# Value turns taken ahead of weight parts, low parts kept in place, earlier key stores and an eight-largest routing in a one-core trunk layer

**Profile.** How to read it: one execution, slowest core, us unless ns; L and a number is a source line. 1 busy time by engine, 2 the same in 40 slices (tenths; PEclk the granted TensorE clock), 3 DMA queues, 4 the chain that set the end, 5 groups by cost and what they waited for, 6 DMA issues and landing times.

```text
span 999.8 us, 14160 instructions
## 1 busy us (share of the span) xinstructions
PE 914.5 (91%) x5649; PEld 605.8 (61%) x5661; DVE 414.0 (41%) x889; ACT 275.9 (28%) x455; POOL 297.9 (30%) x251
## 2 busy tenths in 40 slices
PE   3899999999999999999989999999998989888985
PEld 1589999987999988997633434434433334333431
DVE  3401167436642257578853333323332232222327
ACT  1563544344576488351420000000000000000110
POOL 7255655450434353750101111111111111111204
PEclk9999999999999999999999999999999999999998
DMA  9977055456767754496798999999999999999992
GB/s 351 269 189 151 4 123 130 85 132 216 231 175 245 168 195 138 138 343 252 274 422 331 428 423 426 426 423 425 427 424 427 425 427 425 426 426 425 426 362 94
DMA packets 58491, 295.63 MB, mean 296 GB/s; under 512 B 7593, under 2 KB 9265, under 8 KB 44554
## 3 DMA queue, kind: packets, MB, share of 16 engines
q1 hardware_dynamic: 47512, 277.41, 75.1%
q10 hardware_dynamic: 4914, 9.28, 2.6%
q0 software_dynamic: 6016, 8.26, 2.4%
HBM read 291.55 MB, written 14.70 MB: 306 GB/s over the span
## 4 chain that ended last, share of the span: by engine, by line
PE 55%; DMA 30%; DVE 8%; ACT 3%; issue 3%; SPq 0%; ACTq 0%; POOLq 0%
DMA ring<-in_w_exp_up 19%; PE bank L1575 15%; PE bank L1181 7%; PE bank L1598 7%; PE bank L1183 6%; PE bank L1182 6%; DMA ring<-in_w_in 5%; DMA ring<-in_w_cond 2%; DMA expert_inputs<-hf 1%; DMA ring<-in_w_branch_a 1%; PE bank L1565 1%; DVE hf L2147 1%; PE bank L1587 1%; ACT hf L1026 1%; PE bank L1114 1%
## 5 line engine op out<-in xcount | busy, mean ns | idle before, releaser
L1575 PE MATMUL bank<-ring,hf 128*64 128x512 f32 x992 | 222.2, 600 | 14.8 <-DMA ring<-in_w_exp_up 14.7
L624 POOL TENSOR_TENSOR w_lo<-ring,w_hi 128x1024 fp32r<-128x1024 f32 x72 | 177.3, 2472 | 183.8 <-ACT w_hi L834 183.7
L1181 PE MATMUL bank<-h_hi,w_hi 128*128 128x320 f32 x568 | 179.9, 317 | 3.4 <-ACT vb L783 1.9
L1183 PE MATMUL bank<-h_hi,w_lo 128*128 128x320 f32 x568 | 175.5, 309 | 0.0
L1575 PEld LDWEIGHTS bank<-ring,hf 128*64 128x64 f32 x992 | 78.7, 138 | 155.4 <-issue 155.4
L1026 ACT ACTIVATE hf<-bank 64x512 f32<-64x512 f32 x31 | 18.2, 588 | 429.2 <-PE bank L1575 429.2
L1598 PE MATMUL bank<-ring,he 128*64 128x512 f32 x512 | 130.8, 658 | 0.6 <-DVE he L2151 0.5
L1182 PE MATMUL bank<-h_lo,w_hi 128*128 128x320 f32 x376 | 116.1, 309 | 0.0
L1181 PEld LDWEIGHTS bank<-h_hi,w_hi 128*128 128x128 f32 x568 | 106.7, 188 | 8.7 <-ACT vb L783 2.3
L1183 PEld LDWEIGHTS bank<-h_hi,w_lo 128*128 128x128 f32 x568 | 106.6, 188 | 0.0
L2147 DVE TENSOR_TENSOR hf<-hf,bank 64x512 f32<-64x512 f32 x31 | 21.4, 690 | 200.3 <-ACT hf L1026 200.3
(11 more groups left out here) (423 smaller groups left out, 1274.8 us busy)
## 6 DMA issues: line engine op xcount, KB each, us to landing
ring<-in_w_exp_down SPq DMA_DIRECT2D x32, 2048.0 KB, 30.4
ring<-in_w_exp_gate SPq DMA_DIRECT2D x31, 2048.0 KB, 28.1
ring<-in_w_exp_up SPq DMA_DIRECT2D x31, 2048.0 KB, 32.1
ring<-in_w_in SPq DMA_DIRECT2D x14, 2048.0 KB, 13.8
cond_slot<-in_w_cond SPq DMA_DIRECT2D x8, 2048.0 KB, 8.1
ring<-in_w_cond SPq DMA_DIRECT2D x3, 2048.0 KB, 17.3
extra<-in_w_in SPq DMA_DIRECT2D x2, 2048.0 KB, 22.3
ring<-in_w_branch_b SPq DMA_DIRECT2D x2, 2048.0 KB, 10.9
```

Source lines behind the costliest of these rows:

```text
L624: pool.tensor_tensor(w_lo_of[slot][:, :, c], raw[:, :, c], w_hi[:, :, c].bitcast(F32), ALU.subtract)\
L1181: mm(b, hi[:, k, c], x_hi[:, k, :], start=(k == 0), stop=False)
L1183: last = mm(b, lo[:, k, c], x_hi[:, k, :], start=False, stop=(k == KT - 1))
L1575: last = mm(bank[1][64 * q:64 * q + 64, :], xg[:, k % 4, k // 4, :], ring[s + q][:, k * FF:k * FF + FF], start=(k == 0), stop=(k == KT - 1 ...
```

**Starting point.**

| what | before |
|---|---|
| median of 3 runs | 1004.61 us (1003.84 to 1005.83) |
| the profiled execution: time, span | 1001.57 us, 999.8 us |
| TensorE busy | 914.5 us (91%) |
| VectorE, ScalarE, GpSimd busy | 414.0, 275.9, 297.9 us |
| DMA in all | 295.63 MB, mean 296 GB/s |
| chain that ended last | PE 55%, DMA 30%, DVE 8%, ACT 3%, issue 3% |

**Computes.**

```python
def token_mixer(h, sb_k_past, sb_v_past, gla_s0, p):
    proj = h @ p['w_in']
    (qa, ka, va, ga, lra, qb, kb, vb, gate_a, gate_b) = jnp.split(proj, IN_OFFSETS, axis=-1)
...
    oa, s_new = gla_chunked(qa, ka, va, log_a, gla_s0)
    oa = rms_norm_heads(oa, p['gla_norm_g']).reshape(bsz, t, GLA_V) * jax.nn.silu(ga)
...
    ob = stick_breaking(qb, k_all, v_all, sb_k_past.shape[1]).reshape(bsz, t, SB_W)
    merged = (jax.nn.sigmoid(gate_a) * (oa @ p['w_branch_a'])
              + jax.nn.sigmoid(gate_b) * (ob @ p['w_branch_b']))
    return merged @ p['w_out'], kb, vb, s_new

def hier_moe(h, p):
...
    gi = jnp.argmax(gl, axis=-1)
...
    sel = jnp.take_along_axis(el, gi[:, None, None], axis=1)[:, 0]
    vals, idx = lax.top_k(sel, TOP_K_IN_GROUP)
...
    for e in range(N_EXPERTS):
        he = jax.nn.silu(tok @ p['w_exp_gate'][e]) * (tok @ p['w_exp_up'][e])
        y = y + combine[:, e:e + 1] * (he @ p['w_exp_down'][e]).astype(jnp.float32)
```

**Modification.** The change has these parts. ScalarE takes a turned block of values before it makes the next high part of weights, and the first of the later pieces of the condition's weights comes one projection later. The cached keys are turned, and copied by VectorE, before the decayed keys and no longer behind them, and the exponentials for these are split over two projections. The low parts of the rows stay where they are: the attention's result has another place, the copy of the low parts and ten idle products go, and the first scores wait for four results and no longer for six. The key stores are issued by ScalarE during branch B, and the loads for the router stand earlier among GpSimd's subtractions. One low part of the output weights is made a turn earlier. The two chosen experts are found by the eight-largest operations of VectorE in place of two searches for the first largest, with five idle products fewer beside it. Last, the first expert's down product stands ahead of the turn of the second expert's rows, and the one-hots of the third ahead of the plan for overfull experts.

```diff
+LATER_CONDS = (2, 4, 7, 10, 13, 16, 19, 22)
...
             project(name, i, "in", first)
-            if n % 3 == 1:
-                cond(4 + n // 3, COND_SLOT)
+            if n in LATER_CONDS:
+                cond(4 + LATER_CONDS.index(n), COND_SLOT)
...
         h_lo1 = sb("h_lo1", [P, KT, T], F32R, s1_)
         s1_.close()
-        obT = sb("obT", [P, KT, T], F32, s1)
+        sb("unused_values", [P, KT, T], F32, s1)
...
         gtb = sb("gtb", [P, KT, T], F32, s2)
+        s2_ = ExitStack()
+        obT = sb("obT", [P, KT, T], F32, s2_)
+        s2_.close()
         oa_hi = sb("oa_hi", [P, KT, T], F32R, s2)
-        h_lo2 = oa_hi
...
+        top8 = sb("top8", [P, 3, EPG])
+        top8_at = sb("top8_at", [P, 3, EPG], mybir.dt.uint32)
+        top2_at = sb("top2_at", [P, 3, 2])
...
@@ -640,10 +646,10 @@
             pool.wait_ge(S["gla_stored"], 16 * 6)
             pool.dma_start(x1[:, 0:2, :], a["x_prompt"][0].rearrange("(t p) d -> p t d", p=P)).then_inc(S["x1_in"], 16)
             pool.dma_start(x1[0:64, 2, :], a["x_sample"][0]).then_inc(S["x1_in"], 16)
-            rest(PROJECTIONS.index(group_index("ba", 0)) + 3)
+            rest(PROJECTIONS.index(group_index("bb", 0)) + 4)
             pool.dma_start(w_route[:, :, 0:NG], a["w_group"][0].rearrange("(k p) n -> p k n", p=P)).then_inc(S["x1_in"], 16)
             pool.dma_start(w_route[:, :, NG:NG + E], a["w_router"][0].rearrange("(k p) n -> p k n", p=P)).then_inc(S["x1_in"], 16)
-            rest(PROJECTIONS.index(group_index("ba", 0)) + 4)
+            rest(PROJECTIONS.index(group_index("bb", 0)) + 5)
             pool.dma_start(b_route[:, 0:NG], a["b_group"][0].partition_broadcast(P)).then_inc(S["x1_in"], 16)
...
@@ -787,6 +793,8 @@
                 ins.then_inc(S["taken_act"], 1)
                 g[0] += 1
                 if n in PROJECTIONS:
+                    if GROUPS[g[0]][0] in ("vat", "vbt"):
+                        take(*GROUPS[g[0]][:2])
...
                     level_exp(i // 2 + 1)
-                if i == 19:
+                if i in (19, 20):
 
                     act.wait_ge(S["lev_ps"], LEVELS + 1)
-                    for h in range(GH):
+                    for h in ((0, 1), (2, 3))[i - 19]:
                         for part in (prompt, sample):
                             b = part(bt)[:, h, :]
                             n = SEQ if part is prompt else DSEQ
-                            X.activation(part(ke)[:, h, :], b, ACT.Exp, scale=-1.0, bias=b[:, n - 1:n])
-                    last = X.activation(sample(pd[1]), sample(bt), ACT.Exp)
-                    last.then_inc(S["kd_ready"], 1)
+                            last = X.activation(part(ke)[:, h, :], b, ACT.Exp, scale=-1.0, bias=b[:, n - 1:n])
+                    if i == 20:
+                        X.activation(sample(pd[1]), sample(bt), ACT.Exp).then_inc(S["kd_ready"], 1)
...
                     high(first + 3 + j)
+                if j == 2:
+                    act.wait_ge(S["kb_tok"], 6)
+                    act.dma_start(out["sb_k_prompt"][0, 0].rearrange("(t p) h d -> p t (h d)", p=P), kbtok[:, 0:2, :]).then_inc(S["stored"], 16)
+                    act.dma_start(out["sb_k_sample"][0, 0].rearrange("s h d -> s (h d)"), kbtok[0:64, 2, :]).then_inc(S["stored"], 16)
                 act.wait_ge(S["oa_ready"], j + 1)
                 X.activation(oa_hi[:, j, :], ga[:, j, :], ACT.Copy).then_inc(S["oa_hi_ready"], 1)
 
-            act.wait_ge(S["kb_tok"], 6)
-            act.dma_start(out["sb_k_prompt"][0, 0].rearrange("(t p) h d -> p t (h d)", p=P), kbtok[:, 0:2, :]).then_inc(S["stored"], 16)
-            act.dma_start(out["sb_k_sample"][0, 0].rearrange("s h d -> s (h d)"), kbtok[0:64, 2, :]).then_inc(S["stored"], 16)
...
                     level(i // 2 - 1)
+                if i == 21:
+                    pe.wait_ge(S["lev_taken"], LEVELS + 1)
+                    pe.wait_ge(S["misc_in"], 64)
+                    for j in range(KT):
+                        last = nc.tensor.transpose(bank[6 + j // 4][:, (j % 4) * P:(j % 4 + 1) * P],
+                                                   ck[j // 4][:, (j % 4) * P:(j % 4 + 1) * P], ident[:, :])
+                    last.then_inc(S["ck_t"], 1)
...
-
-            pe.wait_ge(S["misc_in"], 64)
-            for j in range(KT):
-                last = nc.tensor.transpose(bank[6 + j // 4][:, (j % 4) * P:(j % 4 + 1) * P],
-                                           ck[j // 4][:, (j % 4) * P:(j % 4 + 1) * P], ident[:, :])
-            last.then_inc(S["ck_t"], 1)
...
                 if j < 2:
-                    pe.wait_ge(S["go_ready"], 6)
+                    pe.wait_ge(S["go_ready"], 4 + 2 * j)
...
-            idle_products(bank[3], 10)
-            pe.wait_ge(S["h_moved"], 1)
...
                 while done < min(24, (j + 1) * 3):
-                    feat(h_hi, h_lo2)
+                    feat(h_hi, h_lo1)
...
 
-            idle_products(bank[3], 16)
+            idle_products(bank[3], 11)
...
             index(2)
             turn_hidden(0, gs_first)
+            down(0, 0, use_0)
             turn_rows(1, 1, 16)
-            down(0, 0, use_0)
...
 
+            dve.wait_ge(S["ck_t"], 1)
+            for c in range(2):
+                V.tensor_copy(ckT[:, 4 * c:4 * c + 4, :].rearrange("p k s -> p (k s)"), bank[6 + c][:, :]).then_inc(S["ck_ready"], 1)
...
                 V.tensor_copy(ket[:, t, 0:n], bank[3 + t][:, 0:n]).then_inc(S["ket_ready"], 1)
-            dve.wait_ge(S["ck_t"], 1)
-            for c in range(2):
-                V.tensor_copy(ckT[:, 4 * c:4 * c + 4, :].rearrange("p k s -> p (k s)"), bank[6 + c][:, :]).then_inc(S["ck_ready"], 1)
...
-            V.tensor_copy(h_lo2[:, :, :], h_lo1[:, :, :]).then_inc(S["h_moved"], 1)
...
                     m_rest(j - 1)
-                for q in {4: (0,), 5: (1,), 6: (2, 3)}.get(j, ()):
+                for q in {4: (0, 1), 5: (2,), 6: (3,)}.get(j, ()):
...
             ch.done()
-            first_max(selm, e_iota[:, :, :], E, r1[:, 1, :], tmp32, oh1)
-            op(V.scalar_tensor_tensor(out=selm, in0=oh1, scalar=2 * NEG, in1=selm, op0=ALU.mult, op1=ALU.add))
-            first_max(selm, e_iota[:, :, :], E, r1[:, 2, :], tmp32, oh2[:, :, :])
-            V.tensor_tensor(r1[:, 4, :], r1[:, 2, :], r1[:, 1, :], ALU.subtract).then_inc(S["ex_in"], 1)
+            for t in range(3):
+                ch.add(V.max(top8[:, t, :], r32[0][:, t, :]))
+            ch.done()
+            for t in range(3):
+                ch.add(V.max_index(top8_at[:, t, :], top8[:, t, :], r32[0][:, t, :]))
+            V.tensor_tensor(r1[:, 4, :], top8[:, :, 1], top8[:, :, 0], ALU.subtract).then_inc(S["ex_in"], 1)
+            ch.done()
+            op(V.tensor_copy(top2_at[:, :, :], top8_at[:, :, 0:2]))
+            for n, oh in enumerate((oh1, oh2[:, :, :])):
+                ch.add(V.tensor_tensor(oh, e_iota[:, :, :], wide(top2_at[:, :, n], E), ALU.is_equal))
+            ch.done()
...
             one_hots(1, 1, None, SLOT_TURNS[1])
             indexed(1, 1)
+            one_hots(2, 2, None, SLOT_TURNS[2])
...
             V.tensor_copy(plan_i[0:1, 2 * OVER:2 * OVER + 1], bank[4][0:1, 128:129]).then_inc(S["plan_ready"], 1)
-            one_hots(2, 2, None, SLOT_TURNS[2])
```

More of the change, by code:

```diff
@@ L353, in build @@
         names = """const_ready rows_in x_in lra_in misc_in vecs_in x1_in cols_t silu_ready mod_ready xn_ready xn_t xt_ready
-            h_dve h_act h_pool hi_ready lo_ready lra_hi lra_lo h_moved ob_hi_ready ob_lo_ready cond_in
+            h_dve h_act h_pool hi_ready lo_ready lra_hi lra_lo ob_hi_ready ob_lo_ready cond_in
             proj_ready taken_act taken_dve xla_ps la_ready b_ps b_ready dec_ready exp_ready pd_ready lev_ps
```

**Estimate beforehand.** TensorE was taken as the limit up to the output projection, then the stream of expert weights. Terms 1.5 + 1.3 + 2 + 1.5 + 1.5 = 7.8 us, taken as 6.6: 1004.6 - 6.6 = 998.0 us, range 993.0 to 1002.2.

**After the run.** Faster: a run takes 0.78% less time than it did.

The changed kernel takes 994.62 us (median of 18 runs, 991.97 to 1002.53) and the kernel before, run beside it, 1002.67 us (18 runs, 1000.56 to 1006.04). The ratio is 0.9922 with a 95% interval of 0.9909 to 0.9934, that is 7.8 us less, between 6.6 and 9.1. The profiled execution of the changed kernel has a span of 992.7 us, against 999.8.

The account below looks back on a forecast made before the run.

Parts of the forecast that it names:

- Taking the turned blocks of values before the next weight parts: In the projections, which idle 1.9 us behind ScalarE's take of values: turned values taken first were counted as 1.5 us saved.
- turning and copying the cached keys earlier: Copies of 1.21 us between decayed keys and state products move under the projections: 1.3 us saved, with their turns.
- the copy of the low parts with the first scores' wait: Ahead of the first scores: without the 1.41 us copy, and with a wait for four results, 2 us saved.
- Moving the key stores and the router's loads: Branch A's second chunk took 12.57 us beside them; moving both to where the DMA has room saves 1.5 us.
- The first experts: DMA lost 2.7 us there; down product ahead of the gather, and shorter routing, win back 1.5 us.
- The strongest rival: ScalarE falls behind waiting for value turns; TensorE waits about half a microsecond at 16 blocks: about 1007.6 us; slower overall: 0.06.
- The discount from 7.8 to 6.6 us: Over the whole sum: some gain turns into other waits, as VectorE is nearly full behind branch A; 6.6 us taken.

**Why the prediction was right.**

The prediction was 998.0 us, a gain of 6.6 taken from a sum of 7.8; the kernel took 994.6 us, a gain of 7.8 us by the ratio of 0.9922. Way, range and mechanism hold. The prediction started from 1004.6 us, the median of three runs, where 18 runs beside the changed kernel gave 1002.67; so 1.9 of the 3.4 us between 998.0 and 994.6 are the base and not the change.

The main cause is the mixer: TensorE, which is the limit there, lost three holes, and its start of the stick-breaking scores moved 5.8 us ahead, of which 5.5 us are left at the end of that attention and most lasts to the end, because the stream of expert weights starts that much earlier. With the mixer's parts undone and all else changed, the kernel lost 5.6 of the 7.8 us (ratio 0.9978, interval 0.9954 to 1.0003). In the profiled executions the last product that waits for expert weights starts 7.1 us earlier: 0.5 us come from ahead of the mixer's level products, 5.5 from the mixer up to the end of the attention, -0.1 from the branches and the output projection, and 1.2 from the experts.

Point by point. Taking the turned blocks of values before the next weight parts was counted with 1.5 us and turning and copying the cached keys earlier with 1.3; with both put back, together with the split exponentials and the later piece of the condition's weights, the first scores came 2.6 us later and the kernel took 997.35 us. The sum of these two terms was right at the first scores; they were not tried apart.

The step that was sized too small there is the copy of the low parts with the first scores' wait: it was counted with 2 us and measured 3.2 at the first scores, when the copy, its ten idle products and the wait were put back alone. The count looked at the copy, 1.41 us, and the gap behind it, and left out the ten idle products that filled TensorE from 236.35 us while it waited: from the start of the last products of the recurrent attention to the first mask product it was 3.75 us before and 0.58 after. About 1 us of it was given back by the end of the attention, since the last chunk of projection weights took 17.00 us to land and not 16.06; why it did is not shown, as a kernel that asked for it as late as the one with the copy had 17.47.

Moving the key stores and the router's loads was counted with 1.5 us for branch A, and the mechanism was there: the second chunk of branch A landed in 8.0 us and not 12.6, and TensorE's wait of 1.6 us for it went. From the end of the attention to the residual the old form of the stage took 103.7 and 103.9 us, the new one 102.3 in three profiled executions, so the term was right there too. But the sum left out what the router's loads do where they were put. Issued by GpSimd between two subtractions, they held VectorE 1.85 us longer, and TensorE waited 1.5 us in branch B; in two of five profiled executions, that of the changed kernel among them, its clock then fell and the stretch took 103.8 us, so that nothing was left of the gain. With key stores, router's loads and the early low part put back the kernel took 995.46 us, within its interval the time of the changed kernel. With the router's loads alone put back the wait was gone, the chunk took about 10.2 us, the stretch 102.2, and the time did not change measurably (994.79 us): the key stores, with the early low part, carry the gain, and the earlier loads add only the wait, as far as one profiled execution shows.

The first experts were counted with 1.5 us. With the two searches, the old order and the old place of the one-hots, the stretch from the residual to the last expert product took 0.9 us longer in the profile. Over all eight profiled executions it took 477.8 and 478.1 us with the old first experts and 475.8 to 477.1 with the new ones, 1.6 us apart in the mean; so the term was about right. The hole in the stream, 3.8 us before, is 2.8 us after the change. The second expert's gate and up product starts 8.2 us earlier, but this is no measure of the gain: from there the stream decides, and its last chunk is used 7.1 us earlier.

The strongest rival was that ScalarE, waiting for each turn of values, would fall behind and hold TensorE at each of 16 blocks. It did not: TensorE's idle time ahead of the projections' first products fell from 3.4 to 1.5 us.

The discount from 7.8 to 6.6 us was made for new waits. They came, in branch B and in the last chunk, and the copy's larger term made up for them; that the sum before the discount equals the measured 7.8 is luck to that extent. How much each part is worth to within 1 us can't be read from the times, whose intervals are about 2 to 3 us to either side; it rests on the profiled executions.

**What to carry to other kernels.**

Where an engine that is the limit runs filler while it waits, the price of the wait is the whole distance from its last useful product to the next, not the idle time that the profile names. A stream that saturates behind a stage passes on what the stage gains, as it did here, so take a gain to be worth its shift of the stream's start. When loads are moved to another place on GpSimd, look at what VectorE runs beside that place, and not only at how full the DMA is there. Before two profiled executions are compared, see whether the clock fell in one of them: here one fall of the clock hid the whole gain of a stage.

**What the runs showed of the hardware.**

VectorE's small operations were held by GpSimd for whole runs of its work, and not for one instruction: a scaling of 128x16 elements took 5.23 us, while GpSimd issued a DMA, subtracted, and issued two more DMAs. It was not let through from 388.50 to 390.25 us, when GpSimd only issued DMAs, and in all five executions with this order it took 5.21 to 5.23 us. That the issue of DMAs by GpSimd holds VectorE like a subtraction was not expected, and it does not hold for every operation: with the router's loads put back, two of VectorE's subtractions of 128x320 took 1.11 us together (from 415.57 us) beside the issue of the same two loads (415.39 to 417.22), which is no longer than alone. What sets the two apart is not shown.

The same wait of 1.5 us in branch B was followed by a fall of TensorE's granted clock in two of five profiled executions (0.57 in 4 us, against 1.00 in the others), with equal code there. The fall cost 1.5 us: 103.8 us from the end of the attention to the residual with it, 102.3 without.
